# Output projection with shorter column sums and a packed sample tile, and a last feed-forward group that is finished tile by tile

### What does this kernel compute?

```python
mix = concatenate([rms_norm(a, g_attn_out), rms_norm(m, pool_scale)], axis=-1)   # a, m: 512 columns each
x = x + mix @ w_out                                      # 1024 x 1024
x = x + cross_attend(rms_norm(x, g_norm2), ...)
h = relu(rms_norm(x, g_norm3) @ w_up)                    # 1024 x 4096
x = x + (h * h) @ w_down                                 # 4096 x 1024
y = rms_norm(x, g_final)
```

### What was edited?

In the output projection GpSimd adds the eight slices of squares down to two, so that TensorE makes two sums a tile; the sample tile comes second, with its lo part packed beside its hi part, so that it takes two passes in place of three, and ScalarE moves the low rows of the result for VectorE to add. The gain vectors are loaded in the pooling branch before it. SyncE's queue loads x. The sums of the first tile come after its matmuls, and its hi and lo parts are made between those of the weight. In the feed-forward the sample tile moves to the second group, and the last group is finished tile by tile: a semaphore for each tile, additions under the matmuls that remain, GpSimd scales one tile, VectorE the others, and SyncE's queue stores them.

```diff
@@ -611,6 +611,9 @@
                         pool.dma_start(state[:, :], t["state_pool"][0].rearrange("b s c -> (b s) c")).then_inc(s_c, 16)
                         pool.dma_start(w[:, :, :], t["w_pool"][0].rearrange("g c d -> c g d")).then_inc(s_c, 16)
                         pool.dma_start(edge[:, :, :], t["k_edge"]).then_inc(s_c, 16)
+                        for k, name in enumerate(("g_attn_out", "pool_scale")):
+                            pool.dma_start(gain[:, 4 * k:4 * k + 4], t[name][0].rearrange("(c p) -> p c", p=P),
+                                           allow_slow_non_contiguous=True).then_inc(s_gain, 16)
 
...
 
+        tiles = [0, NT - 1] + list(range(1, NT - 1))
+        SAMPLE = 1
+
+        def rows(j):
+            return rows_of(tiles[j])
+
         def cols(j):
-            return slice(j * P, j * P + rows_of(j))
+            return slice(tiles[j] * P, tiles[j] * P + rows(j))
 
         with nc.Block() as block:
 
             @block.sync
             def _(sp):
 
+                for j in range(NT):
...
                 sp.wait_ge(s_lo, KC // 2)
...
                 nc.gpsimd.memset(ones[:, :], 1.0).then_inc(s_one, 1)
-                for k, name in enumerate(("g_attn_out", "pool_scale")):
-                    pool.dma_start(gT[:, 4 * k:4 * k + 4], t[name][0].rearrange("(c p) -> p c", p=P),
-                                   allow_slow_non_contiguous=True).then_inc(s_c, 16)
                 for j in range(NT):
-                    pool.dma_start(x[0:rows_of(j), j, :], x_of(j)).then_inc(s_x, 16)
+                    r = rows(j)
+                    pool.wait_ge(s_sq, j + 1)
+                    parts = sq[:, j % 2, :, 0:r].rearrange("p (k e f) t -> p k e f t", k=2, e=2)
+                    nc.gpsimd.tensor_tensor(parts[:, :, 0], parts[:, :, 0], parts[:, :, 1], ALU.add).then_inc(s_pair, 1)
+                    pool.wait_ge(s_pair, j + 1)
+                    if j >= 2:
+                        pool.wait_ge(s_n, j - 1)
+                    nc.gpsimd.tensor_tensor(both[:, j % 2, :, 0:r], parts[:, :, 0, 0], parts[:, :, 0, 1],
+                                            ALU.add).then_inc(s_both, 1)
 
             @block.tensor
             def _(pe):
-                pe.wait_ge(s_one, 1)
-
                 def sums(j):
-                    r = rows_of(j)
-                    pe.wait_ge(s_sq, j + 1)
+                    r = rows(j)
+                    pe.wait_ge(s_both, j + 1)
                     if j >= 2:
                         pe.wait_ge(s_ms, j - 1)
                     for k in range(2):
-                        for c in range(4):
-                            m = nc.tensor.matmul(psN[j % 2][0:r, k:k + 1], sq[:, j % 2, 4 * k + c, 0:r], ones[:, :],
-                                                 start=(c == 0), stop=(c == 3))
+                        m = nc.tensor.matmul(psN[j % 2][0:r, k:k + 1], both[:, j % 2, k, 0:r], ones[:, :],
+                                             start=True, stop=True)
                     m.then_inc(s_n, 1)
 
-                sums(0)
                 for j in range(NT):
-                    r = rows_of(j)
-                    pe.wait_ge(s_ml, j + 1)
+                    r = rows(j)
+                    if j:
+                        pe.wait_ge(s_ml, j + 1)
+                    else:
+                        pe.wait_ge(s_mh, 1)
 
...
@@ -2063,50 +2081,72 @@
                         if j and c == 0:
                             pe.wait_ge(s_y, 2 * (j - 1) + h + 1)
                         if j == 0 and h == 0:
-                            pe.wait_ge(s_lo, c + 1)
+                            pe.wait_ge(s_hi, c + 1)
+                        if j == SAMPLE:
+                            for n_pass, b in enumerate((w_hi, w_lo)):
+                                m = nc.tensor.matmul(acc[c // 4][h][:, :], m_hi[:, j % 2, c, :], b[:, c, 512 * h:512 * h + 512],
+                                                     start=(c % 4 == 0 and n_pass == 0), stop=(c % 4 == 3 and n_pass == 1))
+                            if c == KC - 1:
+                                m.then_inc(s_mm, 1)
+                            continue
                         for n_pass, (a, b) in enumerate(((m_hi, w_hi), (m_hi, w_lo), (m_lo, w_hi))):
+                            if j == 0 and h == 0 and n_pass == 1:
+                                pe.wait_ge(s_lo, c + 1)
+                            if j == 0 and h == 0 and c == 0 and n_pass == 2:
+                                pe.wait_ge(s_ml, 1)
                             m = nc.tensor.matmul(acc[c // 4][h][0:r, :], a[:, j % 2, c, 0:r], b[:, c, 512 * h:512 * h + 512],
                                                  start=(c % 4 == 0 and n_pass == 0), stop=(c % 4 == 3 and n_pass == 2))
                         if c == KC - 1:
                             m.then_inc(s_mm, 1)
+                    if j == 0:
+                        pe.wait_ge(s_one, 1)
+                        sums(0)
                     if j + 1 < NT:
                         sums(j + 1)
 
             @block.scalar
             def _(act):
                 def squares(j):
-                    r = rows_of(j)
+                    r = rows(j)
                     if j >= 2:
-                        act.wait_ge(s_n, j - 1)
+                        act.wait_ge(s_both, j - 1)
                     nc.scalar.activation(sq[:, j % 2, 0:4, 0:r], aT[:, :, cols(j)], ACT.Square)
                     nc.scalar.activation(sq[:, j % 2, 4:8, 0:r], mT[:, :, cols(j)], ACT.Square).then_inc(s_sq, 1)
 
                 def hi(j):
-                    r = rows_of(j)
+                    r = rows(j)
                     act.wait_ge(s_mg, j + 1)
                     if j >= 2:
                         act.wait_ge(s_mm, 2 * (j - 1))
                     nc.scalar.copy(m_hi[:, j % 2, :, 0:r], mixg[:, :, 0:r]).then_inc(s_mh, 1)
 
-                squares(0)
-                hi(0)
                 for c in range(KC):
                     act.wait_ge(s_w[c], 16)
                     nc.scalar.copy(w_hi[:, c, :], raw[:, c, :]).then_inc(s_hi, 1)
+                    if c == 0:
+                        hi(0)
+                    if c == 2:
+                        squares(0)
                 for j in range(NT):
-                    r = rows_of(j)
+                    r = rows(j)
                     if j + 1 < NT:
                         squares(j + 1)
                         hi(j + 1)
                     act.wait_ge(s_ms, j + 1)
                     nc.scalar.activation(stat[0:r, j, 2:4], stat[0:r, j, 0:2], ACT.Sqrt).then_inc(s_sd, 1)
+                    if j == SAMPLE:
+                        for h in range(2):
+                            act.wait_ge(s_mm, 2 * j + h + 1)
+                            for k in range(2):
+                                m = nc.scalar.copy(low[:, h, k, :], acc[k][h][r:2 * r, :])
+                            m.then_inc(s_low, 1)
 
             @block.vector
             def _(dve):
                 chain = Chain(dve, s_dve)
 
                 def gains(j):
-                    r = rows_of(j)
...
                 def lo(j):
-                    r = rows_of(j)
+                    r = rows(j)
                     dve.wait_ge(s_mh, j + 1)
-                    nc.vector.tensor_tensor(m_lo[:, j % 2, :, 0:r], mixg[:, :, 0:r], m_hi[:, j % 2, :, 0:r].bitcast(F32),
+                    dst = m_hi[:, j % 2, :, r:2 * r] if j == SAMPLE else m_lo[:, j % 2, :, 0:r]
+                    nc.vector.tensor_tensor(dst, mixg[:, :, 0:r], m_hi[:, j % 2, :, 0:r].bitcast(F32),
                                             ALU.subtract).then_inc(s_ml, 1)
 
                 dve.wait_ge(s_c, 32)
                 gains(0)
-                lo(0)
                 for c in range(KC):
+                    if c == 1:
+                        lo(0)
                     dve.wait_ge(s_hi, c + 1)
                     nc.vector.tensor_tensor(w_lo[:, c, :], raw[:, c, :], w_hi[:, c, :].bitcast(F32),
                                             ALU.subtract).then_inc(s_lo, 1)
                 dve.wait_ge(s_x, 16 * NT)
                 for j in range(NT):
-                    r = rows_of(j)
+                    r = rows(j)
                     if j + 1 < NT:
                         gains(j + 1)
...
                     chain(nc.vector.reciprocal(stat[0:r, j, 4:6], stat[0:r, j, 2:4]))
                     for h in range(2):
-                        xh = x[0:r, j, 512 * h:512 * h + 512]
+                        xh = x[0:r, tiles[j], 512 * h:512 * h + 512]
+                        if j == SAMPLE:
+                            dve.wait_ge(s_low, h + 1)
+                            for k in range(2):
+                                chain(nc.vector.scalar_tensor_tensor(xh, low[:, h, k, :], stat[0:r, j, 4 + k:5 + k], xh,
+                                                                     ALU.mult, ALU.add))
                         dve.wait_ge(s_mm, 2 * j + h + 1)
```

(157 more changed lines are left out.)

7 lines of the change are left out of this document (4 added, 3 removed).

### Where does the old version spend its time?

How to read it: one execution, slowest core, us unless ns; L and a number is a source line. 1 busy time by engine, 2 the same in 40 slices (tenths; PEclk the granted TensorE clock), 3 DMA queues, 4 the chain that set the end, 5 groups by cost and what they waited for, 6 DMA issues and landing times. The chain is left out here.

```text
span 1942.2 us, 26717 instructions
## 1 busy us (share of the span) xinstructions
PE 1771.4 (91%) x9800; PEld 1530.4 (79%) x9800; DVE 1025.2 (53%) x1895; ACT 842.8 (43%) x1708; POOL 202.6 (10%) x361
## 2 busy tenths in 40 slices
PE   7997869688999968899799979999999999999996
PEld 5996846576778758688588869999989999889996
DVE  5533648577788865543443345444455444464444
ACT  5311434366677755421455434333334333344343
POOL 0001431043333320100000000000000000000000
PEclk9998979889999989899799999999999999999998
DMA  6722344000000024310132103333334333344341
GB/s 221 205 96 68 109 141 122 19 1 1 1 1 1 1 69 167 117 65 1 65 109 65 44 22 131 130 130 130 130 127 140 113 130 130 130 164 170 131 146 55
DMA packets 110481, 184.55 MB, mean 95 GB/s; under 512 B 19125, under 2 KB 79493, under 8 KB 110304
## 3 DMA queue, kind: packets, MB, share of 16 engines
q1 hardware_dynamic: 98776, 157.44, 24.1%
q0 software_dynamic: 7760, 24.49, 3.8%
q10 hardware_dynamic: 3840, 1.23, 0.3%
HBM read 174.64 MB, written 12.73 MB: 96 GB/s over the span
## 5 line engine op out<-in xcount | busy, mean ns | idle before, releaser
L2986 DVE TENSOR_TENSOR mlp_dn_lo<-top_w_out_raw,mlp_dn_hi 128x1024 fp32r<-128x1024 f32 x96 | 117.7, 1226 | 302.9 <-ACT mlp_dn_hi L2908 302.9
L2823 PE MATMUL mlp_psU<-mlp_xT_hi,mlp_up_hi 128*128 128x384 f32 (+1 forms) x768 | 253.0, 329 | 5.3 <-DVE mlp_up_lo L2980 5.3
L2823 PE MATMUL mlp_psU<-mlp_xT_hi,mlp_up_lo 128*128 128x384 f32 (+1 forms) x768 | 251.8, 328 | 0.0
L2823 PE MATMUL mlp_psU<-mlp_xT_lo,mlp_up_hi 128*128 128x384 f32 (+1 forms) x768 | 251.5, 327 | 0.0
L2908 ACT CAST mlp_dn_hi<-top_w_out_raw 128x1024 fp32r<-128x1024 f32 x96 | 100.6, 1048 | 270.7 <-PE mlp_acc L2845 189.9
L2845 PE MATMUL mlp_acc<-mlp_dn_lo,mlp_h_hi 128*128 128x512 f32 x512 | 200.7, 392 | 0.0
L2845 PE MATMUL mlp_acc<-mlp_dn_hi,mlp_h_lo 128*128 128x512 f32 x512 | 200.4, 392 | 0.0
L2845 PE MATMUL mlp_acc<-mlp_dn_hi,mlp_h_hi 128*128 128x512 f32 x512 | 199.4, 389 | 0.0
L2823 PEld LDWEIGHTS mlp_psU<-mlp_xT_hi,mlp_up_hi 128*128 128x128 f32 x768 | 145.0, 189 | 9.2 <-issue 3.2
L2823 PEld LDWEIGHTS mlp_psU<-mlp_xT_lo,mlp_up_hi 128*128 128x128 f32 x768 | 145.1, 189 | 3.1
L2823 PEld LDWEIGHTS mlp_psU<-mlp_xT_hi,mlp_up_lo 128*128 128x128 f32 x768 | 144.9, 189 | 0.0
(11 more groups left out here) (410 smaller groups left out, 3907.0 us busy)
## 6 DMA issues: line engine op xcount, KB each, us to landing
top_w_out_raw<-in_w_up SPq DMA_DIRECT2D x48, 1024.0 KB
top_w_out_raw<-in_w_down SPq DMA_DIRECT2D x48, 1024.0 KB
top_shared<-in_cache_mem_kv SPq DMA_DIRECT2D x8, 1024.0 KB, 4.9
qkv_w_raw<-in_w_in SPq DMA_DIRECT2D x8, 652.0 KB, 5.4
qkv_w_raw<-in_w_mkv SPq DMA_DIRECT2D x8, 512.0 KB, 6.4
qkv_x_t<-in_x_prompt POOLq DMA_DIRECT2D x8, 512.0 KB, 4.7
cmpin_raw<-in_cache_cmp_kv SPq DMA_DIRECT2D x32, 128.0 KB, 2.9
smp_sel<-in_cache_sel_kv SPq DMA_DIRECT2D x32, 128.0 KB
```

The lines of the kernel that those rows point to most:

```text
L2823: m = nc.tensor.matmul(psU[n % 2][:, 0:w], a[:, u % 2, c, :], b[:, g % 2, c, 0:w], start=(c == 0 and n_pass == 0), stop=(c == KC - 1 and n ...
L2986: nc.vector.tensor_tensor(dn_lo[:, u % 2], dn_raw[:, k, a, :], dn_hi[:, u % 2].bitcast(F32), ALU.subtract).then_inc(s_dl, 1)
```

### What were the times without the change?

| what | us |
|---|---|
| median of 3 runs | 1946.47 (1943.93 to 1948.9) |
| the profiled execution | 1944.3 |
| its span | 1942.2 |
| TensorE busy | 1771.4 (91%) |
| VectorE, ScalarE, GpSimd busy | 1025.2, 842.8, 202.6 |
| from 806.40 to 815.16: TensorE busy, granted clock | 2.48 of 8.76, 0.64 |
| from 815.16 to 819.12: TensorE busy, granted clock | 3.96 of 3.96, 0.50 |
| from 819.12 to 830.13: TensorE busy, granted clock | 10.94 of 11.01, 1.00 |
| from 830.13 to 932.00: TensorE busy, granted clock | 101.60 of 101.87, 1.00 |
| from 1926 to 1943: TensorE busy, VectorE busy | 0.67, 9.55 of 17 |

### What was expected?

TensorE was taken to bound the stretch from 830.1 us to the projection's end, the head and the program's tail waiting for something else. Terms 4.7 + 5.5 + 3.0 + 5.1, some 18.5 us, gave 1928 us, between 1921.5 and 1934.

### Did it help?

New time over old: 0.9891, so faster.

The kernel with the change takes 1925.06 us (median of 4 runs, 1921.61 to 1928.2) against 1945.68 us before (4 runs, 1943.93 to 1948.9). The ratio is 0.9891, with a 95% interval of 0.9872 to 0.991: 20.6 us, 1.1% faster.

What follows compares the result with a forecast made beforehand.

Steps and rivals of the forecast that it cites:

- The start of the projection: Head of the projection: gains loaded ahead, x landing near 821 sets the second tile's start near 825.4; about 4.7 us.
- The sums: Gaps between projection tiles: 16 small sums cost 1.1 us above the usual step, two leave 0.3; 5.5 us over seven gaps.
- Packing the sample tile: Projection's sample tile: 16 of 48 matmuls dropped, 3.7 us, of which 3.0 kept after copies and VectorE passes.
- The tail: Program's end: final scaling 6 us behind the last matmul instead of 10.6, 4.6 us, plus 0.5 us for quicker store issue.
- The strongest way that was named to the other side: Projection and pooling branch: slow GpSimd, late sums at nine tiles, x held up; gives back 22 us, near 1950; slower 0.02.

### Why was the prediction right, and where its terms were off?

The main cause of the 20.6 us is that TensorE makes fewer small sums in the projection of the attention and pooling outputs: the code made eight a tile, recorded as sixteen instructions, and makes two now. With the eight restored and nothing else, the projection took 125.4 us, 10.5 us more than the 114.9 us of the change; 9.2 us of that are the sums, the rest is a lower clock during one tile. By stages, the projection takes 114.9 us instead of 130.7 us and the end of the program behind the last matmul 10.9 us instead of 15.9 us. The prediction, 1928 us, was 3 us above the measured median, inside its range. Its mechanism held in the main; its four terms (4.7, 5.5, 3.0 and 5.1 us) add up to 18.3 us, which it gives as some 18.5 us, and errors of both signs in them partly cancel.

- **The start of the projection: forecast 4.7 us, measured 5.0 us.** The step was that the two gain vectors, loaded ahead, free the first tile, and that the landing of x then sets the second tile's start, 19.0 us after the projection begins. The second tile starts 18.7 us after it, before 23.8 us. With the vectors loaded late again the projection took 8.8 us longer, so the gain doesn't come without the early load; what the move of x to SyncE's queue and the move of the first tile's sums behind its matmuls are worth by themselves wasn't tried. In the trace of the change the landing of x wasn't the last wait. VectorE's split of w_out, slowed by GpSimd's additions from 5.77 to 7.75 us for five slices, ended 14.1 us after the projection began, and x had landed by 14.2 us. TensorE was no earlier: the first tile's last matmul starts at 826.02, the sums at 826.25, and VectorE's mean follows them by 0.54 us, the same as with the vectors loaded late, where VectorE waited 0.88 us for these sums. So an earlier x would have gained next to nothing. In the changed kernel with the old feed-forward, whose projection is the same code, x landed 14.6 us after the projection began, VectorE waited 0.58 us for it, and the second tile started 19.0 us after the projection's start, as forecast and for the forecast's reason. Behind it lies the chain from the first tile's sums through mean, root and two additions, 2.85 us from 826.25 to 829.10.

- **The sums: forecast 5.5 us, measured 8.8 us. This is the mis-sized term.** The forecast took the gap before the sample tile, 1.1 us above the step of 0.233 us, for all seven gaps. In front of a full tile the same 16 recorded instructions took 1.84 us (841.39), not the 1.09 us that they take ahead of the sample tile; a full tile has a stationary operand of 128x128, the sample tile one of 128x64. The gap was 1.71 us above the step. Two sums leave 0.37 us. Six full gaps and one of the sample tile: 6 x 1.34 + 0.74 = 8.8 us. The eight sums put back cost a little more, 9.2 us, since the changed kernel makes the first tile's sums in the head, where they hold up the second tile.

- **Packing the sample tile: forecast 3.0 us, measured 2.06 us.** Sixteen matmuls less are 3.73 us. The prediction named the price, the low rows that go through ScalarE and VectorE before the accumulators come free, and made it 0.7 us; the gap behind the tile is 2.27 us instead of 0.60 us, 1.67 us. With the tile unpacked the gap was 0.60 us again. The two terms together, 10.86 us, account for what the trace shows from the second tile's start to the start of the last addition: 102.41 us before (830.13 to 932.54), 91.62 us with the change (829.10 to 920.72), 10.79 us.

- **The tail: forecast 5.1 us, measured 5.0 us, by two errors that cancel.** The last scaling was to end 6 us behind the end of the last matmul instead of 10.6 us; it ends 7.2 us behind it (1915.69 to 1922.93), a gain of 3.3 us and not 4.6 us. The step that failed is that GpSimd's two passes fit beside VectorE: while GpSimd multiplied two tensors (1917.56 to 1919.91), VectorE's scaling, which began at 1917.86, took 3.13 us instead of 1.28 us. With GpSimd taken out and VectorE scaling one tile more, each scaling took 1.28 us and the last ended 0.6 us sooner. The other way, the stores gain 1.7 us and not the 0.5 us put down for them: from the last scaling to the end of the span it is 3.27 us, before 4.96 us, with SyncE's queue instead of GpSimd's and the last tile stored in two halves. These two reasons weren't separated. That the term comes out is luck.

- **What the prediction left out: 2 us inside the feed-forward.** With the sample tile in the second group a change of group follows it, and there TensorE waits 2.24 us for VectorE's split of w_up, where between two full groups it waited 0.81 us: VectorE has two more additions to make first, those of the moved low rows, 0.67 us each. They stood in the tail before, so part of the tail's gain is only moved. With the old feed-forward in the changed kernel that stage took 771.0 us in place of 773.1 us and the tail 5.1 us more, so the net worth of the feed-forward's part is 3.0 us, not the 5.1 us forecast for the tail. Of the 2.1 us, 1.4 us are this wait; the rest stays open.

On GpSimd beside VectorE the Trainium skill, page "SBUF — State Buffer", section "Who interferes with whom", says that a VectorE instruction with two inputs in SBUF contends with a GpSimd instruction that reads SBUF, that the pair of ports they share is an exclusive lock, and that issue order decides which of the two blocks. The trace agrees: the scaling of two SBUF tensors, issued second, lost 1.85 us, a little less than the 2.05 us that GpSimd's multiplication still had to run, while two additions with one input in PSUM (1916.06) took 1.27 us beside GpSimd, as they did alone.

The strongest way that was named to the other side, GpSimd's additions several times slower and late sums at every tile, didn't come about: an addition of GpSimd that took 1.60 us beside VectorE's split took 0.74 us behind it, but TensorE's gap at full tiles is 0.60 us throughout, and the pooling branch, whose x the early loads might have held up, took 82.8 us against 82.4 us.

The sum of the stages is 19.0 us (15.8 + 5.0 - 1.8), the medians say 20.6 us; the difference is within the scatter of stages that the change doesn't touch.

### What carries over to other kernels?

Read the price of a repeated group from the shape that repeats: the gap at the one odd tile was 1.1 us, the gap at the other six 1.7 us. Before a second engine takes over elementwise work, look whether both will have two inputs in SBUF at that moment; if that is on the path, the help can cost more than it gives, as at this program's end, and if a wait for something else follows anyway, as at the projection's head, it is free. Work that is moved off the program's end is not gone: ask who waits for it at its new place. Where unchanged stages scatter by more than the part in question, weigh the part by its own stage in the traces.

### What did the hardware show that was not expected?

Between the first and the second tile of the projection TensorE only makes the small sums and waits. In the trace of the change, and in that with the gains loaded late, the second tile's first matmul starts 3.08 us after the first tile's last one, and the granted clock stayed at 1.00. In the four other variants this time was longer, and behind it the clock fell to its lower level for some microseconds: with the sample tile unpacked 3.26 us (0.70 from 829.33 to 833.00), with the old feed-forward 3.56 us (0.62 from 824.40 to 828.50), without GpSimd at the end 3.64 us (0.64 from 823.20 to 827.30), with sixteen sums 4.43 us (0.51 from 825.65 to 829.00). In the second and third of these four the projection is the same code as in the change, but x landed later. Whether the length of the pause alone decides isn't shown. The fall made the sample tile 1.5 us longer each time. Where that tile was packed and the sums few, 1.2 us of this were hidden, since the gap behind it, which waits for the low rows, shrank from 2.27 to 1.10 us.

Two transfers of 2 KB each, of single 4-byte elements, had their data in place 8.1 us after the projection began when 4.5 MB of x were started beside them, 3.9 us when x came behind them.
